# Running sums of the DeltaNet gates for all slots at once, from a forward and a backward part

## What was changed

The two parts of the gates, forward and backward, are kept in a new tile `g_ways` (each zero where the other direction holds) and still added into `g_slot`. The running sums of all six slots are then two matmuls each, accumulated in PSUM: the forward part with a forward mask, the backward part with a backward mask, 48 columns wide. The chunk totals take all six slots in one matmul. The per-slot constant `upto` (768 columns) gives way to `sums` (4 masks, 512 columns); `after` stays as a constant, as another step uses it.

```diff
-        upto.append(same * np.where(back, n[:, None] >= n[None, :], n[:, None] <= n[None, :]))
...
-    parts["upto"], parts["after"] = np.concatenate(upto, 1), np.concatenate(after, 1)
+    parts["sums"] = np.concatenate([same * m for m in (n[:, None] <= n[None, :], n[:, None] >= n[None, :], n[:, None] > n[None, :], n[:, None] < n[None, :])], 1)
+    parts["after"] = np.concatenate(after, 1)
...
         g_slot = after("g_slot", [P, SLOTS, DH])
+        g_ways = after("g_ways", [P, 2, SLOTS, DH])
...
-            ident = CONST_COLS["upto"][0]
+            ident = CONST_COLS["sums"][0]
...
                         for p in range(2):
-                            for s in range(SLOTS):
-                                o = (s * 2 + hf) * 4
-                                last = mm(bank[64 * p:64 * p + 64, o:o + 4], const("ones64", rr), g_slot[rr, s, p::2], start=True, stop=True)
+                            ends = bank[64 * p:64 * p + 64, 0:8 * SLOTS].rearrange("q (s f h) -> q s f h", s=SLOTS, f=2)[:, :, hf, :]
+                            last = mm(ends, const("ones64", rr), g_slot[rr, :, p::2], start=True, stop=True)
                         tiles_apart(last)
-                    for kind_, mask in enumerate(("upto", "after")):
-                        for s in range(SLOTS):
-                            o = 8 * SLOTS + (kind_ * SLOTS + s) * 8
-                            last = mm(bank[:, o:o + 8], slot_mask(mask, s), g_slot[:, s, :], start=True, stop=True)
+                    for kind_ in range(2):
+                        o = 8 * SLOTS * (1 + kind_)
+                        for way in range(2):
+                            c = P * (2 * kind_ + way)
+                            last = mm(bank[:, o:o + 8 * SLOTS], const("sums", cols=(c, c + P)), g_ways[:, way].rearrange("p s h -> p (s h)"), start=way == 0, stop=way == 1)
...
-                    for src, dst in ((ba[:, :, 0:16], b_slot), (sp[:, 0], g_slot)):
+                    for src, dst, one, two in ((ba[:, :, 0:16], b_slot, b_slot[:], slot_back[:]), (sp[:, 0], g_slot, g_ways[:, 0], g_ways[:, 1])):
...
-                            v.tensor_tensor(dst[:, first:last, :], mine[:, :, 0:8], ahead[:, first:last, :], ALU.mult)
-                            ins = v.tensor_tensor(slot_back[:, first:last, :], mine[:, :, 8:16], back[:, first:last, :], ALU.mult)
+                            v.tensor_tensor(one[:, first:last, :], mine[:, :, 0:8], ahead[:, first:last, :], ALU.mult)
+                            ins = v.tensor_tensor(two[:, first:last, :], mine[:, :, 8:16], back[:, first:last, :], ALU.mult)
                         link(ins)
-                        ins = v.tensor_tensor(dst[:], dst[:], slot_back[:], ALU.add)
+                        ins = v.tensor_tensor(dst[:], one, two, ALU.add)
```

More of the change, by code:

```diff
@@ L107, in core_constants @@
     parts = {"ident": np.eye(P), "exchange": np.pad(np.eye(T)[::-1], ((0, P - T), (0, 0)))}
-    upto, after, incl, strict = [], [], [], []
+    after, incl, strict = [], [], []
     use = np.zeros((2, P, SLOTS))
@@ L593, in slot_mask @@
         def slot_mask(name, s):
-            w = P if name in ("upto", "after") else CHUNK
+            w = P if name == "after" else CHUNK
             return const(name, cols=(w * s, w * s + w))
```

## The computation

```python
g = -jnp.exp(a_log.astype(f32)) * jax.nn.softplus(da.astype(f32).reshape(B, S, 2, DN_HEADS) + dt_bias.astype(f32))
# gated_delta_rule, per direction; g as (B, heads, chunks, 64)
gc = jnp.cumsum(g, axis=-1)
...
g_last = gc[..., -1]
q_in = q * jnp.exp(gc)[..., None]
k_up = k * jnp.exp(g_last[..., None] - gc)[..., None]
```

## Baseline

| | |
|---|---|
| time, median of 3 runs | 555.8 us (555.22 to 557.45) |
| profiled execution, its own time | 560.18 us |
| its span, slowest core (core 1) | 558.4 us; cores 549.3 to 558.4 us |
| TensorE busy | 473.5 us (85%), 6112 matmul records |
| VectorE, ScalarE, GpSimd busy | 328.5 us (59%), 245.2 us (44%), 142.7 us (26%) |
| granted TensorE clock, mean of core 1 | 0.92 |
| chain that ended last | PE 68%, DVE 12%, issue 7%, ACT 7%, DMA 3% |
| constants, one load | 1776.5 KB |

### Its profile

The page is one execution under the profiler, slowest core; times in us unless marked ns, Lnnn a source line. Parts: engine busy times, 40 slices in busy tenths (PEclk is TensorE's granted clock), DMA queues, the critical chain, the costliest instruction groups (busy, mean ns, idle before and its releaser), DMA issues.

```text
span 558.4 us, 14469 instructions; the slowest of 8 cores (549.3 to 558.4 us)
## 1 busy us (share of the span) xinstructions
PE 473.5 (85%) x6112; PEld 332.2 (59%) x6112; DVE 328.5 (59%) x639; ACT 245.2 (44%) x448; POOL 142.7 (26%) x194
## 2 busy tenths in 40 slices
PE   1659966938998797988986997989999599899997
PEld 1558965936766775776753674757666234455531
DVE  1940649291264567778456758577867435898530
ACT  4710686334352353343542522544441515998520
POOL 0230001125049137339388017201301000000000
PEclk9778988776699798999998999889999799999999
DMA  8950221110251123322431221275869588999993
GB/s 201 343 178 1 77 76 38 39 38 1 75 184 48 40 83 110 114 79 75 129 116 39 80 77 40 77 234 185 254 220 337 182 251 300 342 320 335 335 318 126
DMA packets 23733, 85.10 MB, mean 152 GB/s; under 512 B 2649, under 2 KB 3569, under 8 KB 23541
## 3 DMA queue, kind: packets, MB, share of 16 engines
q1 hardware_dynamic: 23669, 84.18, 46.3%
HBM read 83.63 MB, written 0.27 MB: 150 GB/s over the span
## 4 chain that ended last, share of the span: by engine, by line
PE 68%; DVE 12%; issue 7%; ACT 7%; DMA 3%; POOL 2%; SPq 0%; DVEq 0%; ACTq 0%; POOLq 0%
PE g_bank L904 18%; PE g_bank L866 7%; PE g_bank L882 5%; PE g_bank L893 4%; PE g_bank L829 3%; PE d_bank L996 3%; DVE dnc L1655 3%; PE d_bank L819 3%; PE d_bank L966 2%; ACT w_hi L1333 2%; DVE w_lo L1592 2%; PE d_bank L1009 2%; PE d_bank L1014 2%; PE g_bank L888 2%; PE d_bank L1035 2%
## 5 line engine op out<-in xcount | busy, mean ns | idle before, releaser
L1592 DVE TENSOR_TENSOR w_lo<-raw,w_hi 128x1024 fp32r<-128x1024 f32 x52 | 67.4, 1298 | 62.8 <-ACT w_hi L1333 62.8
L2118 POOL TENSOR_TENSOR nm<-nn,cst 128x256 f32<-128x256 f32 x72 | 55.0, 764 | 66.0 <-PE d_bank L968 40.8
L1333 ACT CAST w_hi<-raw 128x1024 fp32r<-128x1024 f32 x52 | 54.3, 1045 | 37.5 <-PE g_bank L904 22.8
L1655 DVE SCALAR_TENSOR_TENSOR dnc<-g_bank,par,dnc 128x270 f32<-128x270 f32 x64 | 28.9, 494 | 42.6 <-ACT dnc L1379 41.7
L1893 DVE TENSOR_TENSOR yx<-yx,d_bank 128x512 f32<-128x512 f32 x48 | 30.7, 680 | 14.4 <-PE d_bank L1009 14.4
L882 PE MATMUL g_bank<-hT_hi,w_hi 128*128 128x274 f32 x128 | 30.1, 320 | 5.9 <-DVE dnc L1655 4.5
L882 PE MATMUL g_bank<-hT_lo,w_hi 128*128 128x274 f32 x128 | 29.3, 313 | 0.0
L882 PE MATMUL g_bank<-hT_hi,w_lo 128*128 128x274 f32 x128 | 29.1, 312 | 0.0
L966 PEld LDWEIGHTS d_bank<-yx,nm 64*64 64x64 f32 x480 | 17.4, 140 | 19.6 <-issue 15.8
L904 PE MATMUL g_bank<-w_hi,hown_hi 128*66 128x512 f32 (+1 forms) x62 | 28.6, 462 | 0.0
L966 PE MATMUL d_bank<-yx,nm 64*64 64x64 f32 x480 | 21.3, 230 | 8.4 <-issue 4.6
(11 more groups left out here) (410 smaller groups left out, 1256.0 us busy)
## 6 DMA issues: line engine op xcount, KB each, us to landing
raw<-in_stream SPq DMA_DIRECT2D x77, 512.0 KB, 4.2
raw_more<-in_stream SPq DMA_DIRECT2D x27, 512.0 KB, 6.5
raw_late<-in_stream SPq DMA_DIRECT2D x25, 512.0 KB, 6.3
raw_chain<-in_stream SPq DMA_DIRECT2D x15, 512.0 KB, 6.7
xt<-in_xs SPq DMA_DIRECT2D x5, 512.0 KB, 10.6
cst<-in_consts SPq DMA_DIRECT2D x1, 1776.5 KB, 19.2
mx<-in_mem SPq DMA_DIRECT2D x1, 1024.0 KB, 7.6
bias<-bias_rows SPq DMA_DIRECT2D x1, 664.1 KB
```

What stands on the lines that cost most here:

```text
L1333: copy(hi_of(u), raw_of(u)).then_inc(hi_made, 1)
L1592: v.tensor_tensor(lo_of(u), raw_of(u), hi_of(u).bitcast(F), ALU.subtract).then_inc(lo_made, 1)
L1655: ins = v.scalar_tensor_tensor(y, g_filled(fg + b)[:, j:j + n], param("conv", j * 12 + (c + 4) % 12), y, ALU.mult, ALU.add)
L2118: say(g_.tensor_tensor(nm[:, b, l % 2], nn[:, b], four(pair_mask(l)), ALU.mult), nm_made)
```

## Forecast, written ahead of the run

TensorE was taken to set the pace: the sums at 2.8 us in place of 9.96 take about 7 us off the path, part given back at low clock and in idle time, 5.5 to 6 us net; predicted 550.0 us, range 547.0 to 553.5.

## Measured

Faster: a run takes 1.4% less time than it did.

| | before | after |
|---|---|---|
| time, median | 555.8 us (5 runs) | 549.17 us (5 runs) |
| ratio, 95% interval | | 0.9861 (0.9822 to 0.99) |
| profiled execution, its own time | 560.18 us | 549.17 us |
| its span, slowest core | 558.4 us (core 1) | 547.4 us (core 3) |
| constants, one load | 1776.5 KB | 1648.5 KB |

The medians are 6.6 us apart; the ratio alone is 1.0% to 1.8%. The change made the kernel faster, and the forecast of 550.0 us in 547.0 to 553.5 us held.

What follows compares the result with a forecast made beforehand.

Steps and rivals of the forecast that it cites:

- The step lies on the path of the core that sets the end: 24 column-sum and 12 running-sum matmuls for `gates_b`, 9.96 us, form a gapless chain of waits on TensorE before the products.
- A matmul here costs its weight load and issue, not its columns: Column-sum matmuls at 0.195 us and running-sum matmuls at 0.44 us stay nearly unchanged in price with 24 and 48 columns.
- the three terms: New step: four column-sum matmuls 0.8 us, four running-sum matmuls 1.8 us, wider output some 0.2 us; 2.8 us in all.
- The 0.2 us set aside for the wider output: In the new step, some 0.2 us added for matmul outputs of 24 and 48 columns in place of 4 and 8.
- The price is that of the clock that the step had: Matmul prices were read from the old column-sum and running-sum rows, where TensorE ran at granted clock 0.50 (1.2 GHz).
- The constants count as nothing: The constants' load shrinks by 256 columns, 0.13 MB of 1.78, counted as no gain.
- About 3.5 us might be given back at the low clock: Products behind the sums: if the clock rises at the old moment, 7 us more run at half speed, costing about 3.5 us.
- the 7: About 7 us off TensorE's path, from sums taking 2.8 us in place of 9.96.
- later idle time: TensorE idle time, 11% from 200 to 333 us, may swallow a little of the gain.
- half speed: Products after the sums at the low clock: a 512-column product took 0.63 us in place of 0.39.
- The net of 5.5 to 6 us: Whole kernel: expected gain after part of the about 7 us off TensorE's path is given back.
- The way to the other side, low clock or late weights further on: Shifted work meets later low-clock stretches or late weight loads on the slowest core, ending at 557 us; slower by over 0.5%: 0.04.

## Review

### Why the prediction was right

The measured gain is the shorter step on TensorE's path: with the 8 matmuls issued again until there were 36, at their new widths and with the new constants, the kernel took 558.7 us against 557.55 us of the kernel before beside it (ratio 1.0004), while the change as made took 549.17 us against 555.8 us. So the gain of 6.6 us came from issuing 8 matmuls in place of 36, as a matmul here costs nearly the same at either width.

- *The step lies on the path of the core that sets the end.* Right. The chain of waits runs on TensorE alone from 130.7 us, 2.9 us before the step, to beyond its end. The step shrank from 10.04 to 2.90 us on the slowest cores (the forecast's 9.96 us is the sum of its pieces, without the short gaps between them), and ScalarE's wait for the bank shrank by the same 7.1 us. Each half of the change gave about half: with the totals alone in 4 matmuls the kernel took 553.2 us, with the sums alone in 4 matmuls 553.27 us, against 557.55 us for neither.

- *A matmul here costs its weight load and issue, not its columns.* Right, and more so than assumed. The forecast was 0.8, 1.8 and 0.2 us for the three terms, 2.8 us in all; measured was 0.95 us (0.43 and 0.44 us of work with a short gap behind each) and 1.94 us, 2.90 us in all. The 0.2 us set aside for the wider output was right in size by luck, as it is not the width: 12 matmuls of 48 columns took 5.35 us and 12 of 8 columns 5.29 us. It is a fixed end of a run of matmuls: at 48 columns 24 records took 5.35 us and 8 took 1.94 us, so a record costs 0.213 us and 0.24 us are left over once, about as much as the last record, 0.41 us long, outlasts that pace.

- *The price is that of the clock that the step had.* Right. At a granted clock of 0.50, where most cores ran the step, a record with 64 columns of weights took 97 ns and one with 128 took 213 ns; with the sums alone in 4 matmuls the slowest core ran the totals at the higher clock, and there a 64-column record took 57 ns (1.37 us for 24). The Trainium skill, page "TensorE: Matmul & The Clock Gate", section "LDWEIGHTS (loading the stationary operand)", has the load's time grow with the number of weight columns alone, at columns / 1.2 in ns, which is 53 ns for 64 and 107 ns for 128. The trace agrees with that at the higher clock (57 ns); at 0.50 the records took 1.8 and 2.0 times the page's figures.

- *The constants count as nothing.* Right. With 192 unused columns put back the kernel took 549.94 us against 557.55 us of the kernel before beside it, the whole gain.

- *About 3.5 us might be given back at the low clock.* Not there, and this is the term that was mis-sized: some 1 to 1.5 us were taken off the 7, for a clock that might rise at the old moment and for later idle time. The clock rose about 5 us after the products resumed, at 140.9 us in place of 148.5 us, and in both kernels the 6.6 us behind the step had a clock of 0.61. On the five cores that had run the whole step at 0.50 before, the stretch from the step to the next scan level shrank from 16.4 us to 9.4, as much as the step itself to within 0.2 us. The price of a product at the low clock was read from records that overlap: they last 0.63 and 0.39 us, but the products started 0.43 us apart at the low clock (143.93 and 144.36 us) and 0.23 us apart at the high one (149.49 and 149.72 us), so "half speed" holds.

- *The net of 5.5 to 6 us.* Measured 6.6 us between the medians, or 7.7 us by the ratio (0.0139 of 555.8), with an interval of 5.6 to 9.9 us. That the total came so near is in part luck, as deviations pull opposite ways. No loss where the clock rises raised the gain. On the other side three of the eight cores had run all or part of the totals at a higher clock before the change (1.00 on one, 0.81 on two), and in the mean of all cores the stretch to the next scan level shrank by 6.45 us, not by 7.1. How much of that reaches the slowest core's time is not shown.

- *The way to the other side, low clock or late weights further on.* It came about in part, and did not outweigh the gain. In the profile of the changed kernel the clock of six of the eight cores fell again some 24 us after it had risen. These are the busy times of the slowest core, 3, in that stretch (us, PE, PEld, DVE, ACT, POOL, granted clock, DMA):

```profile
164.80:168.20 3.40, 3.40 (x69) 3.06 (x73) 0.42 (x1) 0.65 (x2) 3.09 (x5) 0.51 0.02 5
```

and of core 0 at the same place of the work, and of core 1 of the kernel before:

```profile
160.50:163.90 3.40, 3.02 (x86) 2.73 (x87) 0.82 (x3) 0.65 (x2) 3.08 (x5) 1.00 0.02 5
172.40:175.80 3.40, 2.94 (x85) 2.66 (x86) 0.83 (x3) 0.65 (x2) 3.09 (x5) 1.00 0.02 5
```

From the next scan level to the end of the chain over the chunks the six cores took 237.0 to 237.1 us at a mean clock of 0.95, cores 0 and 7, which were spared this, 233.5 us at 0.97; their whole spans are 544.4 to 547.4 us against 537.0 and 536.9 us. Of the kernel before only core 2 had such a stretch at that place, but other ones later, and its slowest core took 240.4 us. So cores of one execution were 3.6 us apart with how the low-clock stretches fell on their work. That the shift of the work brought this one on is not shown: the changed kernel with 192 unused columns has it on seven cores, and the kernel before and the one with the matmuls issued again on one core of sixteen, but no run moves the work and nothing else. The waits of TensorE over these 240 us are nearly the same in both kernels. Before, on core 1, by line and what ended them (us in total, times, longest us):

```profile
PE d_bank L953 <- DVE yx L1893: 5.9, 3, 3.2
PE d_bank L974 <- DVE S L1929: 3.2, 1, 3.2
```

and after, on core 3:

```profile
PE d_bank L954 <- DVE yx L1894: 5.9, 3, 3.1
PE d_bank L975 <- DVE S L1930: 3.2, 1, 3.2
```

No late weights show among the longest of them.

### What to carry to other kernels

Where a run of small matmuls stands on the path, count the instructions and look at the columns last: 12 matmuls of 48 columns took as long as 12 of 8, so work for all slots goes into one instruction, even if the sum must be split in two parts that are accumulated. Price such a run from its own rows at the clock that it had, and check the count by issuing the new instructions as often as the old. Two profiles are not a measurement of the whole: these were 11.0 us apart where the medians were 6.6 us apart, and the distance between two marks on every core told which part was the change's. Read the granted clock far behind the change too: after this one a low-clock stretch stood at another place of the work on six of eight cores, and cores of one execution were 3.6 us apart with it.

### What the runs showed of the hardware

Small matmuls kept TensorE busy in the profile without keeping its clock up. Core 2 of the kernel before began the step at the full clock and lost it on the way. These are its busy times by stretch (us, PE, PEld, DVE, ACT, POOL, granted clock, DMA):

```profile
133.00:135.80 2.80, 2.70 (x48) 2.53 (x48) 0.64 (x3) 0.00 (x0) 2.40 (x5) 1.00 0.02 6
135.80:141.00 5.20, 5.17 (x25) 5.17 (x26) 0.00 (x0) 0.00 (x0) 0.30 (x1) 0.51 0.00 0
141.00:146.00 5.00, 5.00 (x17) 3.49 (x17) 1.23 (x1) 2.45 (x5) 0.00 (x0) 0.50 0.27 105
146.00:148.00 2.00, 2.00 (x23) 1.34 (x23) 0.31 (x1) 1.42 (x3) 0.00 (x0) 0.95 0.22 55
```

TensorE was 96% to 99% busy through the step, the clock fell from 1.00 (2.4 GHz) to 0.51 (all but a moment at 1.2 GHz) inside it, and rose only about 5 us into the 512-column products. On core 7 of the kernel with the 8 matmuls issued again until there were 36, the step was as dense, with the wide matmuls, and stayed at 0.50:

```profile
133.30:143.10 9.80, 9.69 (x72) 9.44 (x72) 0.58 (x3) 0.00 (x0) 3.20 (x5) 0.50 0.01 2
```

The Trainium skill, page "TensorE: Matmul & The Clock Gate", section "What's actually happening", says that the gate follows how busy the engine has been. The trace does not bear that out for this step: the profile shows the engine 99% busy while the clock fell to its lower level and stayed there. Why was not tried here.
